# A transformer stack on one core: attention groups and output-product pieces reordered in the first layer and in two block layers

### Which function is being tuned?

```python
# first layer
q, k, v, b_gate, c_gate, hc = jnp.split(rms_norm(h) @ a_w_in, splits, axis=-1)   # 3072 columns
attn = diff_attention(rope(q), rope(k), v, lam, lambda_init, subln)              # normalised per head
conv = b_gate * causal_short_conv(c_gate * hc, a_conv_w)
h = h + concatenate([attn, conv]) @ a_w_out
# each block layer: mixers of 256 columns each, in the order sliding window, MLA, NSA, MoBA;
# NSA is the gated sum of a selected, a windowed and a compressed branch
h = h + gate * (concatenate([swa, mla, nsa, moba]) @ w_out)
```

### What does the change do?

In the first layer the value rows come before the gate slots, the gate slots come in another order, and TensorE computes one half of a gate slot between the steps of each attention group; VectorE does the convolution in two parts. In the block layers all groups use one score buffer and the compressed branch comes before MLA. The dummy matmuls of the tail are gone. Each mixer is transposed and split by itself, `w_out` is stored in eight half slots, one for a mixer and a side of 512 columns, and five of the eight are multiplied ahead of MLA's transposes, the other three behind them. The result then stands in banks 2, 3 (left side) and 0, 1 (right side), and VectorE adds it side by side.

```diff
-TAIL = 8
-STEP_HALVES = ((12, 13), (14, 15), (16, 17), (18, 19), (19, 20), (21, 22), (23, 23), (24, 24))
+STEP_HALVES = ((12, 14), (15, 16), (17, 18), (19, 19), (20, 22), (23, 24), (24, 24), (24, 24), (25, 25), (26, 26),
+               (26, 26), (27, 27))
+GROUPS = 12
+MIXER_TILE = (0, 6, 4, 2)
+OUT_ORDER = ((0, 0), (1, 0), (2, 0), (0, 1), (1, 1), (2, 1), (3, 0), (3, 1))
 W_QK = 0
-W_BCH = W_QK + 4
-W_V = W_BCH + 6
-W_OUT0 = W_V + 2
+W_V = W_QK + 4
+W_BCH = W_V + 2
+W_OUT0 = W_BCH + 6
+BCH_TILE = (4, 8, 6, 10, 0, 2)
...
-    return [(kind, qb, 0) for kind in ("swa", "moba", "nsas", "nsaw", "mla", "nsac") for qb in range(QB)]
+    return [(kind, qb, 0) for kind in ("swa", "moba", "nsas", "nsaw", "nsac", "mla") for qb in range(QB)]
 def score_bank(block_layer, g, i):
-    return 0 if block_layer is not None and i <= TAIL else 2 * (g % 2)
+    return 0
...
                     b = score_bank(layer, g, i)
-                    if layer is not None and 1 <= i <= TAIL:
+                    if i >= 1:
                         pe.wait_ge(max_ready, g)
-                    elif i >= 2:
...
             rowsT(0)
             tiles(W_QK, 4, 0, True)
-            tiles(W_BCH, 1, 4, False)
-            pe.wait_ge(projT_kept, 4)
-            pe.wait_ge(tables_in, 16)
-            for t in range(8):
-                last = pe.matmul(ps[:, 4 + t // 2, (t % 2) * S:(t % 2 + 1) * S], col("rot0"), zqk[:, t, :],
-                                 start=True, stop=True)
-            last.then_inc(rot_ready, 1)
-            tiles(W_BCH, 6, 4, False, 1)
+            def rotations():
+
+                pe.wait_ge(projT_kept, 4)
+                pe.wait_ge(tables_in, 16)
+                for t in range(8):
+                    last = pe.matmul(ps[:, 4 + t // 2, (t % 2) * S:(t % 2 + 1) * S], col("rot0"), zqk[:, t, :],
+                                     start=True, stop=True)
+                last.then_inc(rot_ready, 1)
+
+            pe.wait_ge(projT_kept, 2)
+            value_rows(W_V, 0, rotations)
+
+            def gate_tile(s, i):
+
+                if i == 0 and s >= 2:
+                    pe.wait_ge(projT_kept, 4 + s - 1)
+                feature_tile(2 * (W_BCH + s) + i, 2 + s % 2, i)
+
+            scores, transposes, mix = attention_parts(None)
             pe.wait_ge(roped, 1)
-            value_rows(W_V)
-            pe.wait_ge(projT_kept, 10)
             pe.wait_ge(vrows_kept, 1)
-            parts = attention_parts(None)
-            parts[0](0)
-            parts[0](1)
-            attention_rest(parts, 0, 4)
+            scores(0)
+            for i in range(4):
+                gate_tile(i, 0)
+                if i + 1 < 4:
+                    scores(i + 1)
+                transposes(i)
+                gate_tile(i, 1)
+                mix(i)
+            for s in (4, 5):
+                for i in range(2):
+                    gate_tile(s, i)
             pe.wait_ge(heads_ready, 1)
             cat_transpose(4)
             pe.wait_ge(catT_kept, 2)
-            pe.wait_ge(conv_ready, 1)
-            row_product(W_OUT0, 4, branch=True)
+            row_product(W_OUT0, 4, branch=True, at_four=lambda: pe.wait_ge(conv_ready, 1))
...
-                dense = [(lambda: in_tile(4, (0,)), lambda: in_tile(4, (1,))),
-                         (lambda: in_tile(5, (0,)), lambda: in_tile(5, (1,))),
-                         (lambda: in_tile(6, (0,)), lambda: in_tile(6, (1,))),
-                         (mla_queries, mla_keys),
-                         (mla_values, lambda: compress(0, 0)),
-                         (lambda: compress(0, 1), lambda: compress(1, 0)),
-                         (mla_rotations, lambda: compress(1, 1)),
-                         (compressed_columns, compressed_heads)]
+                def turn_mixer(n):
+
+                    if n == 2:
+                        pe.wait_ge(heads_ready, 3 + l)
+                    else:
+                        pe.wait_ge(mixed_kept, GROUP_BASE[1 + l] + (2, 4, None, 12)[n])
+                    pe.wait_ge(catT_kept, 6 + 4 * l + n)
+                    for f in range(2):
+                        for t in range(QB):
+                            c = slice((MIXER_TILE[n] + f) * P, (MIXER_TILE[n] + f + 1) * P)
+                            last = pe.transpose(ps[:, 7, f * S + t * P:f * S + (t + 1) * P], rows[:, t, c], ident)
+                    last.then_inc(catT_ready, 1)
+
+                out_end = [None]
+
+                def out_part(w, piece, t):
+
+                    n, h = piece
+                    pe.wait_ge(catT_kept, 6 + 4 * l + n + 1)
+                    for k in range(2):
+                        f = MIXER_TILE[n] + k
+                        out_end[0] = product(ps[:, (2, 0)[h] + t, :], [v[:, f, t * P:(t + 1) * P] for v in (x_hi, x_lo)],
+                                             [v[:, k, :] for v in w], n == 0 and k == 0, n == 3 and k == 1)
+
+                def out_piece(p):
+
+                    w = half_slot(2 * (n0 + B_OUT) + p, 2)
+                    for t in range(QB):
+                        out_part(w, OUT_ORDER[p], t)
+                    out_end[0].then_inc(half_done, 1)
+
+                def both(*parts_):
+                    for part in parts_:
+                        part()
+
+                def first_out():
+                    pe.wait_ge(mla_ready, l + 1)
+                    out_piece(0)
+
+                dense = [(lambda: in_tile(4), lambda: in_tile(5, (0,))),
+                         (lambda: in_tile(5, (1,)), lambda: in_tile(6, (0,))),
+                         (lambda: in_tile(6, (1,)), mla_queries),
+                         (mla_keys, mla_values),
+                         (lambda: both(lambda: compress(0, 0), lambda: compress(0, 1)), lambda: compress(1, 0)),
+                         (lambda: compress(1, 1), mla_rotations),
+                         (compressed_columns, compressed_heads),
+                         (lambda: turn_mixer(0), first_out),
+                         (lambda: turn_mixer(1), lambda: out_piece(1)),
+                         (both, both),
+                         (lambda: turn_mixer(2), lambda: out_piece(2)),
+                         (both, lambda: out_piece(3))]
                 parts = scores, transposes, mix = attention_parts(l)
                 pe.wait_ge(projT_kept, job0 + 3)
                 scores(0)
                 pe.wait_ge(vrows_kept, 2 + l)
                 for i, (first, second) in enumerate(dense):
+                    if i == 7:
+                        pe.wait_ge(cmp_kept, l + 1)
                     first()
                     if i == 1:
                         pe.wait_ge(projT_kept, job0 + 5)
-                    if i + 1 == TAIL:
+                    if i == 9:
                         pe.wait_ge(mla_ready, l + 1)
-                    scores(i + 1)
+                    if i + 1 < GROUPS:
+                        scores(i + 1)
                     transposes(i)
                     second()
                     mix(i)
-                scores(TAIL + 1)
-                pe.wait_ge(cmp_kept, l + 1)
-                attention_rest(parts, TAIL, 12, 5)
-                pe.wait_ge(mixed_kept, GROUP_BASE[1 + l] + 12)
-                pe.wait_ge(heads_ready, 3 + l)
-                cat_transpose(8)
-                pe.wait_ge(catT_kept, 10 + 4 * l)
-                row_product(n0 + B_OUT, 4, branch=True)
+                out_piece(4)
+                turn_mixer(3)
+                w = []
+                for t in range(QB):
+                    for n, p in enumerate((5, 6, 7)):
+                        if t == 0:
+                            w.append(half_slot(2 * (n0 + B_OUT) + p, 2))
+                        out_part(w[n], OUT_ORDER[p], t)
+                        if t == 1:
+                            out_end[0].then_inc(half_done, 1)
+                    if t == 0:
+                        out_end[0].then_inc(first_rows, 1)
...
             zb, zc, zh = zbch[:, 0:4, :], zbch[:, 4:8, :], zbch[:, 8:12, :]
-            link(dve.tensor_tensor(zc, zc, zh, ALU.mult))
+
+            def convolve(j, splits):
+
+                dve.wait_ge(projT_kept, 4 + 2 * j + 2)
+                pair = slice(2 * j, 2 * j + 2)
+                link(dve.tensor_tensor(zc[:, pair], zc[:, pair], zh[:, pair], ALU.mult))
+                for i in range(2 * j, 2 * j + 2):
+                    ins = dve.tensor_scalar(zh[:, i, :], zc[:, i, :], col("conv", 3 * i + 2, 1), None, ALU.mult)
+                link(ins)
+                for tap in (1, 0):
+                    split_to(splits[tap])
+                    lag = 2 - tap
+                    for i in range(2 * j, 2 * j + 2):
+                        ins = dve.scalar_tensor_tensor(out=zh[:, i, lag:S], in0=zc[:, i, 0:S - lag],
+                                                       scalar=col("conv", 3 * i + tap, 1), in1=zh[:, i, lag:S],
+                                                       op0=ALU.mult, op1=ALU.add)
+                    link(ins)
+
```

(174 more changed lines are left out.)

3 lines of the change are left out of this document (removed).

### What does the profiler show before the change?

One profiled execution on the slowest core, in us unless ns is written; L12 is line 12 of the kernel. 1 busy time (PEld: TensorE's weight loads), 2 busy tenths in 40 slices (PEclk: granted clock), 3 DMA queues, 4 the chain that ended last, 5 costly groups with the idle time before them and its releaser, 6 DMA issues.

```text
span 2113.0 us, 27808 instructions
## 1 busy us (share of the span) xinstructions
PE 1970.7 (93%) x11046; PEld 1695.0 (80%) x11046; DVE 1592.0 (75%) x1993; ACT 1192.9 (56%) x1638; POOL 26.9 (1%) x32
## 2 busy tenths in 40 slices
PE   6879999977999999999999999788899999989998
PEld 6869998866878787878787878678789988868997
DVE  4657887555898989898989899568479984746555
ACT  4434434433787777777777777456444445544443
POOL 0010000000000000000000000000000000000000
PEclk9989999988999999999999999999899999989999
DMA  7417886433988989898989899433058973214551
GB/s 289 159 60 266 333 349 246 170 112 117 368 330 337 348 327 347 336 341 342 343 331 348 337 342 357 149 140 117 23 194 341 353 280 127 102 39 153 196 181 59
DMA packets 71405, 512.02 MB, mean 242 GB/s; under 512 B 8162, under 2 KB 8546, under 8 KB 9826
## 3 DMA queue, kind: packets, MB, share of 16 engines
q1 hardware_dynamic: 69536, 504.40, 63.4%
q10 hardware_dynamic: 1732, 5.77, 0.8%
HBM read 509.08 MB, written 1.05 MB: 241 GB/s over the span
## 4 chain that ended last, share of the span: by engine, by line
PE 79%; DVE 13%; ACT 5%; issue 2%; POOL 1%; DMA 0%; POOLq 0%; ACTq 0%; SPq 0%; DVEq 0%
PE ps L516 24%; PE ps L518 23%; PE ps L517 23%; DVE w_lo L1238 6%; ACT w_hi L2000 2%; PE ps L871 2%; PE ps L718 1%; PE ps L670 1%; PE ps L525 1%; PE ps L684 1%; PE ps L889 1%; ACT score L2108 1%; POOL stat L2401 1%; PE ps L776 1%; PE ps L533 1%
## 5 line engine op out<-in xcount | busy, mean ns | idle before, releaser
L1238 DVE TENSOR_TENSOR w_lo<-ring,w_hi 128x1024 fp32r<-128x1024 f32 x862 | 1045.8, 1224 | 373.9 <-ACT w_hi L2000 347.8
L2000 ACT ACTIVATE w_hi<-ring 128x1024 fp32r<-128x1024 f32 x862 | 911.8, 1061 | 694.9 <-PE ps L518 688.5
L516 PE MATMUL ps<-w_hi,x_hi 128*128 128x512 f32 (+1 forms) x1072 | 416.3, 391 | 11.6 <-DVE x_lo L1507 5.7
L518 PE MATMUL ps<-w_hi,x_lo 128*128 128x512 f32 (+1 forms) x1072 | 408.7, 384 | 0.0
L517 PE MATMUL ps<-w_lo,x_hi 128*128 128x512 f32 (+1 forms) x1072 | 407.8, 383 | 0.0
L516 PE MATMUL ps<-x_hi,w_hi 128*128 128x256 f32 x1248 | 357.9, 287 | 8.6 <-DVE x_lo L1353 4.4
L517 PE MATMUL ps<-x_lo,w_hi 128*128 128x256 f32 x1248 | 354.2, 284 | 0.0
L518 PE MATMUL ps<-x_hi,w_lo 128*128 128x256 f32 x1248 | 354.0, 284 | 0.0
L516 PE MATMUL ps<-w_hi,h_hi 128*128 128x512 f32 (+1 forms) x716 | 285.4, 399 | 18.7 <-DVE h_lo L1753 15.8
L517 PE MATMUL ps<-w_lo,h_hi 128*128 128x512 f32 (+1 forms) x716 | 279.2, 390 | 0.0
L518 PE MATMUL ps<-w_hi,h_lo 128*128 128x512 f32 (+1 forms) x716 | 278.6, 389 | 0.0
(11 more groups left out here) (263 smaller groups left out, 1448.5 us busy)
## 6 DMA issues: line engine op xcount, KB each, us to landing
ring<-in_stream SPq DMA_DIRECT2D x479, 1024.0 KB, 4.9
con<-in_consts ACTq DMA_DIRECT2D x1, 2048.0 KB, 21.4
arena<-in_ln_rows ACTq DMA_DIRECT2D x3, 512.0 KB, 4.4
resid<-in_x SPq DMA_DIRECT2D x1, 1024.0 KB, 6.2
arena<-in_fin_row ACTq DMA_DIRECT2D x2, 512.0 KB, 3.7
out<-rows SPq DMA_DIRECT2D x2, 512.0 KB, 2.6
arena<-in_w_s ACTq DMA_DIRECT2D x1, 512.0 KB, 6.0
con<-in_consts ACTq DMA_DIRECT2D x1, 237.0 KB, 4.0
```

The costliest lines, as they stand in the source:

```text
L516: pe.matmul(out_, lhs[0], rhs[0], start=start, stop=False)
L518: return pe.matmul(out_, lhs[1], rhs[0], start=False, stop=stop)
L1238: dve.tensor_tensor(lo, ring[:, q % RING, a:a + HALF], hi.bitcast(F32), ALU.subtract)\
L2000: act.activation(half_buffer(m)[0], ring[:, q % RING, a:a + HALF], ACT.Copy).then_inc(hi_ready, 1)
```

### How fast was the old version?

| what | value |
| --- | --- |
| median of 3 runs | 2114.14 us |
| the profiled execution's own time, and its span | 2114.8 us, 2113.0 us |
| mean granted clock of TensorE | 0.967 |
| TensorE busy | 1970.7 us, 93% |
| VectorE busy | 1592.0 us, 75% |
| ScalarE busy | 1192.9 us, 56% |
| chain that ended last | PE 79%, DVE 13%, ACT 5%, issue 2%, POOL 1% |
| one `w_lo` split (L1238, 862 of them) | 1224 ns |
| one `w_hi` split (L2000, 862 of them) | 1061 ns |

### What was predicted before the run?

The prediction took the kernel to be bound by TensorE almost everywhere, waiting in chains through VectorE and ScalarE where the change acts. Sum: 2114 - 10 (first layer) - 28 (two blocks) = 2076 us, range 2054 to 2099.

### Faster or slower?

Run time went up by 0.57%.

The changed kernel takes 2122.37 us (median of 8 runs, 2121.3 to 2123.99); the kernel before, run beside it, 2114.43 us. The ratio is 1.0057, with a 95% interval of 1.0042 to 1.0073: slower by about 8 us between the medians and 12 us by the ratio. The profiled execution of the changed kernel took 2121.69 us, its span is 2119.9 us.

What follows compares the result with a forecast made beforehand.

Steps and rivals of the forecast that it cites:

- The first layer, 9 to 10 us less: First layer, attention and output product: gate slots between attention steps fill about 18 us of idle TensorE, net 9 to 10 us less.
- 4 us for the rotation: First layer: a new TensorE wait of some 4 us, as the rotation has only half the value product to hide behind.
- 5 us for the last gate slot: First layer: a new wait of some 5 us ahead of that slot, whose split stands behind the heads on VectorE.
- The blocks, 14 us less each: Block layers: five of eight output pieces go where dummies and gaps were, 14 us less in each of two blocks, 28 in all.
- The splits of the weights only move earlier: Block layers: weight splits only move earlier, with VectorE busy 11.6 of 26.5 us in the tail; no cost was given.
- Part of the gaps return: Block layers' last groups: single-buffered, with no filler for group 9, so part of the gaps return; no separate size given.
- about 15 us of pieces moved: Block layers: five of the output product's eight pieces, about 15 us of work, go where dummies and gaps were.
- "About 10 us" of dummies: Block-layer tail: eight batches of dummy matmuls, 1.36 us each in the chain, about 10 us.
- The way to a slower kernel, about 2124 us: Last five groups expose chains, clock falls, pieces at half speed: some 5 us more per block, no first-layer gain; slower: 0.06.

### Why was the prediction wrong?

Forecast: 2076 us, faster, as the sum of 10 us less in the first layer and 14 us less in each block layer. Measured: 2122.37 us, slower.

**The main cause** is the order of small work in VectorE's and ScalarE's own programs. In each block layer the changed schedule puts the low part of a weight, and of a mixer's tile, behind the next attention group's softening (mask and maximum), though TensorE needs the split first. Putting one more weight split ahead of the softening at two of the twelve steps, with nothing else altered, took the changed kernel from 1.0057 to 0.9949 of the time before. Putting the mixers' tiles and the compressed keys ahead took it to 0.9968, and both together to 0.9871, 2082.87 us. VectorE's and ScalarE's busy time in the first of the two blocks was the same to within 1 us in all four.

**The first layer, 9 to 10 us less: about right.** It ends 9.0 us earlier in the changed kernel's trace, and 6.6 to 7.3 us earlier in the traces of four other kernels with the same first layer. Of the new waits that were forecast, 4 us for the rotation measured 2.6 us, and 5 us for the last gate slot, whose split stands behind other work of VectorE, 5.2 us. With the first layer's half of the change alone the kernel took 2104.08 us (0.9962), 8.9 us less between the medians.

**The blocks, 14 us less each: wrong.** They took 9.1 and 5.1 us more. The step that failed was this one: "The splits of the weights only move earlier; VectorE is busy just 11.6 of 26.5 us in the tail." A busy share says that the work fits, not that it comes in time. The forecast priced such a late split in the first layer (the 5 us for the last gate slot) and put it at nothing in the blocks. VectorE had the same 80 to 81 us of work in a block in every version. But it works its program in order, and one split whose input was ready by 1417.9 us started at 1425.4, behind a softening that waited for TensorE's scores and a 3.35 us reciprocal. TensorE stood still for 4.7 us there and 3.4 us at the second such place, both ahead of the tail for which the busy share was read, and 2.2 and 3.0 us ahead of two of the output pieces. The Trainium skill, page "TensorE: Matmul & The Clock Gate", section "Architectural detail: the array is 16× 32×32, not 1× 128×128", states that ScalarE's and VectorE's queues are strictly first in, first out; the trace agrees, with those 7.5 us between ready and started.

**"Part of the gaps return": mis-sized, and counted once where it costs twice.** The forecast set a gain of 14 us against about 15 us of pieces moved, which leaves about 1 us for gaps. Idle TensorE in block 0 grew from 14.9 to 23.4 us. The long waits were followed by slow matmuls: the same 24 took 5.48 us behind the 4.7 us wait, at a granted clock of 0.51 (for the most part the 1.2 GHz level), and 3.11 us without it, at 1.00 (2.4 GHz). Against the kernel with both reorderings, which runs the same 761 matmuls, the changed one lost 9.6 us to idle time (23.4 against 13.8) and 12.7 us to slower matmuls (114.75 against 102.04 us busy). The clock cost more than the waits. The Trainium skill, page "TensorE: Matmul & The Clock Gate", section "Part 1: The HAM clock gate", says that "the default state is throttled, and activity releases the throttle"; the granted clock here agrees: 0.85 over the changed block, with 23.4 of 138.1 us idle, and 0.96 over the reordered one, with 13.8 of 115.8 us idle.

**"About 10 us" of dummies as time to be won: not borne out.** Without them the tail of block 0 in the kernel before took 50.5 instead of 50.4 us, at a clock of 0.76 instead of 0.93, and the tail of block 1 took 45.4 instead of 50.6 us, at 0.89 instead of 0.92; the whole kernel took 1.0032 of its time. In neither block did 10 us come back. That useful pieces can take their place is shown only with the pieces ready in time, in the kernel with both reorderings.

**The way to a slower kernel, about 2124 us: near in time, half right in cause.** The clock did fall and pieces did run slowly. But it blamed the single score buffer and the lost dummies, and gave the first layer no gain. One buffer put into the kernel before cost it 0.5% (1.0048), with a wait of scores for a softening that the changed kernel does not have; its share in the loss stays open. It is not what decides: the kernel with both reorderings has one buffer and no dummies and is 1.3% faster than before. In that kernel the blocks gain 13.2 and 13.9 us, close to the 14 us forecast for each, though 3 us are lost again between them and the whole kernel is 28 us faster where 38 were forecast. The gain was there, and the order of two in-order programs withheld it.

### What carries over to other kernels?

When work is interleaved on one engine, write out the programs of the engines that feed it in the order of need: what the next matmul reads goes ahead of what the one after reads, above all ahead of anything that itself waits for the matmul engine. A low busy share of the feeding engine is no sign that its products come in time: VectorE was busy 68% of the stretch with the two longest waits for it (54.6 of 80.8 us) and 45% of the one with the output pieces (25.9 of 57.3 us). Price a long wait of TensorE with the matmuls behind it as well; here the slow matmuls cost more than the waits (12.7 against 9.6 us).

### What did the runs show that was not expected?

One tail does not tell what dummy matmuls cost. The same 40, removed from each of two blocks that run the same program, left one tail at 50.5 against 50.4 us and made the other 45.4 against 50.6 us. With equal idle time (7.0 and 6.8 us) the real matmuls ran at a granted clock of 0.76 in the one and 0.89 in the other. And two digits in one list of split positions moved a 2.1 ms kernel by 1.1% (1.0057 to 0.9949), more than the whole first-layer half of the change (0.9962).
